# Two PSUM banks instead of three for the latent-attention scores, the third for the dense fills

### What does this kernel compute?

```
h = rmsnorm(x); q_sb, k_sb, v_sb, c_q, c_kv, k_rope = split(h @ w_in)
# stick-breaking attention: 8 heads of 64, strictly causal
z = q k^T * scale;  a = exp(log_sigmoid(z) + suffix sums of log_sigmoid(-z));  o_sb = a v
# latent (MLA) attention: 8 heads, 64 + 32 rotary dimensions, causal softmax
s = (q_nope k_nope^T + q_rope k_rope^T) * scale;  o_mla = softmax(s) v_mla
x = x + concat(rmsnorm(o_sb), rmsnorm(o_mla)) @ w_out
u = causal_conv3(rmsnorm(x) @ w_up);  x = x + (silu(gate) * val) @ w_down     # 1024 -> 2 x 2816 -> 1024
out = rmsnorm(x)
```

### What does the change do?

In stages that are not LIGHT, an m piece's scores take bank 0 or 1 when one of them is free in the list, and banks 0 to 2 otherwise. Dense fills of these stages may take bank 2 as well, except from the second s piece of a run of s pieces to the end of that run (`held[2]`). What is computed, and the order of the steps, are unchanged; only banks, and so the waits on them, are.

```diff
-    held = {3: [], 4: [], 5: []}
+    held = {2: [], 3: [], 4: [], 5: []}
...
             if (p.typ == "m" or p.no == P - 1 or LIGHT[p.k]) and run:
+                if len(run) > 1:
+                    held[2].append((run[1][0], run[-1][1]))
                 if len(run) > 2:
                     held[3].append((run[2][0], run[-1][1]))
...
             low = [b for b in (0, 1, 2) if bk.until[b] < idx]
-            if LIGHT[stage] or (p.typ == "m" and low):
+            pair = [b for b in (0, 1) if bk.until[b] < idx]
+            if p.typ == "m" and pair and not LIGHT[stage]:
+                bank = bk.choose([0, 1], idx)
+            elif LIGHT[stage] or (p.typ == "m" and low):
                 bank = bk.choose([0, 1, 2], idx)
...
-                    db = [3, 5, 6, 7]
+                    db = [3, 5, 6, 7] if LIGHT[stage] else [2, 3, 5, 6, 7]
```

### Where does the old version spend its time?

One profiled execution on the slowest core, in us unless ns is written; L12 is line 12 of the kernel. 1 busy time (PEld: TensorE's weight loads), 2 busy tenths in 40 slices (PEclk: granted clock), 3 DMA queues, 4 the chain that ended last, 5 costly groups with the idle time before them and its releaser, 6 DMA issues.

```text
span 2518.2 us, 37429 instructions; the slowest of 8 cores (2504.2 to 2518.2 us)
## 1 busy us (share of the span) xinstructions
PE 2229.2 (89%) x10728; PEld 1006.6 (40%) x10728; DVE 1466.7 (58%) x2372; ACT 1868.7 (74%) x3640; POOL 741.5 (29%) x572
## 2 busy tenths in 40 slices
PE   4367989889999999999998999999999979999897
PEld 1123434344444444444443444444444434344343
DVE  2145646546775566655676475656576469633664
ACT  1046679768888999989487369957898869999473
POOL 3111225421343202341245223432043114320252
PEclk9678989999999999999999999999999989999899
DMA  8667789976545474445754674354643433332342
GB/s 171 201 201 220 178 205 226 222 239 190 158 140 162 146 207 142 126 128 159 240 161 133 211 224 133 127 189 152 188 144 115 144 127 108 119 112 70 117 138 89
DMA packets 180942, 406.76 MB, mean 162 GB/s; under 512 B 21248, under 2 KB 105728, under 8 KB 180736
## 3 DMA queue, kind: packets, MB, share of 16 engines
q1 hardware_dynamic: 173680, 378.67, 47.6%
q0 software_dynamic: 7056, 25.69, 6.5%
HBM read 354.99 MB, written 79.17 MB: 172 GB/s over the span
## 4 chain that ended last, share of the span: by engine, by line
PE 56%; DVE 13%; ACT 11%; issue 8%; DMA 8%; SPq 1%; POOL 1%; DVEq 0%; ACTq 0%; POOLq 0%
PE pb L56 56%; DVE yb L68 6%; ACT eb L59 3%; DMA wb<-wsl 3%; ACT yb L59 3%; ACT a_sb L59 2%; DMA gt<-pos 2%; DVE ob L68 1%; DVE lks L62 1%; DVE x L68 1%; DMA q_s<-stg 1%; DMA q_n<-stg 1%; DVE hb L68 1%; DVE yb L65 1%; ACT ml_sb L59 1%
## 5 line engine op out<-in xcount | busy, mean ns | idle before, releaser
L56 PE MATMUL pb<-hb,wsl 128*128 128x512 bf16 x3712 | 914.9, 385 | 58.4 <-DVE yb L68 33.1
L59 ACT ACTIVATE a_sb<-pb 128x512 bf16<-128x512 f32 (+2 forms) x1152 | 637.0, 587 | 170.7 <-PE pb L56 158.4
L68 DVE SCALAR_TENSOR_TENSOR yb<-pb,cf_sb,yb 128x511 f32<-128x511 f32 x704 | 525.9, 748 | 215.7 <-ACT yb L59 191.1
L62 DVE TENSOR_TENSOR lks<-lks,sp_sb 128x512 bf16<-128x512 bf16 (+2 forms) x576 | 319.3, 559 | 472.7 <-PE pb L56 463.1
L56 PEld LDWEIGHTS pb<-hb,wsl 128*128 128x128 bf16 x3712 | 355.8, 99 | 493.2 <-DVE yb L68 62.4
L56 PE MATMUL pb<-a_sb,vq 128*128 128x512 bf16 (+3 forms) x1280 | 429.1, 350 | 9.7 <-DVE ob L71 6.1
L62 POOL TENSOR_TENSOR yb<-yb 128x512 f32<-128x512 f32 x176 | 236.3, 1343 | 565.2 <-DVE yb L62 467.9
L56 PE MATMUL pb<-gt,wsl 128*128 128x512 bf16 x1408 | 356.3, 384 | 40.0 <-POOL gt L62 17.5
L59 ACT ACTIVATE e_sb<-pb 128x512 f32<-128x512 f32 (+2 forms) x576 | 336.4, 584 | 62.4 <-PE pb L56 61.5
L59 ACT ACTIVATE sp_sb<-e_sb 128x512 bf16<-128x512 f32 (+2 forms) x576 | 355.8, 618 | 28.3 <-DVE lks L62 27.7
L62 POOL TENSOR_TENSOR gt<-yb,sg 128x512 bf16<-128x512 f32 x176 | 204.9, 1164 | 299.4 <-ACT sg L59 296.9
(11 more groups left out here) (72 smaller groups left out, 2162.6 us busy)
## 6 DMA issues: line engine op xcount, KB each, us to landing
wsl<-wb SPq DMA_DIRECT2D x340, 512.0 KB, 3.8
xr<-x SPq DMA_DIRECT2D x88, 512.0 KB, 5.5
wsl<-w_all POOLq DMA_DIRECT2D x46, 512.0 KB, 10.8
wb<-wsl SPq DMA_DIRECT2D x46, 512.0 KB, 9.5
out<-x SPq DMA_DIRECT2D x32, 512.0 KB, 3.7
vq<-v_s SPq DMA_DIRECT2D x80, 192.0 KB, 3.4
vq<-v_m SPq DMA_DIRECT2D x80, 192.0 KB, 3.2
kq<-k_s SPq DMA_DIRECT2D x80, 128.0 KB, 3.1
```

The lines of the kernel that those rows point to most:

```text
L56: return self.at(self.eng.matmul(*args, **kw))
L59: return self.at(self.eng.activation(**kw))
L62: return self.at(self.eng.tensor_tensor(**kw))
L68: return self.at(self.eng.scalar_tensor_tensor(**kw))
```

### How long did it take before?

| what | value |
| --- | --- |
| two timed executions | 2531.43 and 2796.9 us, median 2664.17 us |
| profiled execution, its time | 2519.74 us |
| profiled execution, its span (slowest core) | 2518.2 us |
| the eight cores' spans | 2504.2 to 2518.2 us |
| TensorE busy | 2229.2 us, 89% |
| ScalarE busy | 1868.7 us, 74% |
| VectorE busy | 1466.7 us, 58% |
| chain that ended last, TensorE's part | 56% |
| mean granted TensorE clock, by core | 0.955 to 0.963 |

### Faster or slower?

The kernel now needs 1.4% more time.

The kernel became slower: 2555.08 us (median of 11 runs) against 2522.04 us (median of 10) for the kernel before; the ratio is 1.0142, 95% interval 1.0122 to 1.0163, about 36 us. Ratios leave out executions in which the cores of a die ran at a lower clock, such as the one of 2796.9 us that lifts the median ahead of the prediction to 2664.17 us.

The account below looks back on a forecast made before the run. TensorE and ScalarE were both taken as nearly full in long-stage latent attention. Fill gains less score waits lose 2 to 3 us in each of the two longest stretches, less elsewhere, plus bunches: about +10 us, 2537 us, range 2508 to 2585.

Parts of the forecast that it names:

- With two banks 0.1 us is left, so this rhythm just holds: Pure latent-attention runs: exponentials come every 0.50 us, scores last 0.39 us; two banks leave 0.1 us, a third gave 0.6.
- TensorE stops one piece sooner behind a bunch of dense activations; the 10.4 us of waits should about double, and half is lost, 5 us in the longest stretches: Latent attention beside dense work: scores wait for the exponential two pieces back; half of 10 us added waits is lost.
- ScalarE starves where it has no dense work queued: Beside dense quanta of about 1.02 us: two waiting exponentials cover 1.0 us, three covered 1.5; shares the 5 us loss.
- Fills gain 2 to 3 us a stretch from a fourth bank: Dense fills beside latent attention wait for a VectorE eviction one fill older; 2 to 3 us gained of 7.2 us waits.
- TensorE's idle time, 3.9 and 5.3 us, is all that could be given back: In two nearly full latent-attention stretches of 125 and 110 us, TensorE's idle time limits what better banks could gain.
- the likeliest class, within 2%: Whole kernel: the time stays within 2% of the kernel before, given a chance of 0.86.
- The way to the other side: Dense work always feeds ScalarE's queue, only eviction waits go: about 2510 us, not slower; no separate chance given.

### Why was the prediction right on the side and too small in the size?

**The main cause of the measured outcome.** A score bank is taken for a round trip of 1.08 us: score matmul, exponential on ScalarE, and the two hand-overs. Over two banks this allows a score every 0.54 us at best, where three banks let ScalarE's 0.49 us decide, and a score behind dense activations waits for the exponential two pieces back and not three. So taking the third PSUM bank from the latent-attention scores lengthens the six stretches in which the long stages run latent attention by 40.8 us (mean of eight cores), against 39.0 us in the profiled span. With the scores alone on two banks, and the fills left on their old ones, the kernel took 2560.21 us, 1.0151 of the kernel before; the whole change took 2555.08 us, 1.0142. The two-bank scores are all of the loss, in two parts: 21.2 us inside bursts of scores (rows of scores with no dense fill between), and the rest where a burst meets the fills.

**"With two banks 0.1 us is left, so this rhythm just holds": this step failed.** The prediction took 0.50 us, the pace at which exponentials follow each other, for the time that one needs (1.00 us of two pieces, less 0.50 and the score's 0.39, leaves its 0.1), and put the hand-overs at nothing. A bank is free only when its exponential has ended, and one lasts 0.59 to 0.60 us, as successive ones overlap. The round trip of a bank is 0.39 us of score, 0.04 us to the exponential's start, 0.60 us of exponential and 0.06 us to the next score: 1.08 us unrounded, or 0.54 us a piece with two banks, over the 0.49 us at which ScalarE had set the pace. Inside bursts, behind their first interval, this costs 21.2 us. With exponentials over half of the columns (0.38 us on the mean) in both kernels, this part is 0.0 us. The Trainium skill, "ScalarE: Activation LUTs", section "What ACT_TABLE_LOAD costs", states 186 ns plus 0.833 ns a column for an activation with immediate operands, and that back-to-back ones overlap by about 93 ns; for 512 columns that makes 613 ns for one and 520 ns of pace, an estimate from that page. The trace agrees within 6%: 0.60 us and 0.49 us.

**"TensorE stops one piece sooner behind a bunch of dense activations; the 10.4 us of waits should about double, and half is lost, 5 us in the longest stretches": the mechanism was right, the size was not.** Waits of score matmuls and their weight loads for exponentials rose from 52.5 to 177.9 us in the whole kernel, 3.4 times, and in the stretch where the prediction read its 10.4 us, from 10.1 to 37.2 us. At the head of a burst the score needs the exponential of a piece from before the fills, and that stands in ScalarE's queue behind the fills' own activations. In the kernel after, around one such place (start, us, engine):

```profile
2206.83 0.39 PE L56 MATMUL pb<-qmp,kq 96*128 96x512 bf16 x1
...
2207.27 1.02 PE L56 MATMUL pb<-hb,wsl 128*128 128x512 bf16 x4
2207.31 0.78 ACT L59 ACTIVATE yb<-pb,cf_sb 128x512 f32<-128x512 f32 x1
...
2207.97 2.25 ACT L59 ACTIVATE a_sb<-pb 128x512 bf16<-128x512 f32 x4
2208.13 0.38 PE L56 MATMUL pb<-qmp,kq 96*128 96x512 bf16 x1
...
2208.63 0.10 PEld L56 LDWEIGHTS pb<-qmp,kq 96*128 96x128 bf16 x1 [0.40 <-ACT a_sb L59]
```

The score of 2206.83 was done at 2207.22, but its exponential starts at 2207.97, behind a dense activation; the second score after the fills waits for its end, to 2208.63. The first interval of a burst was 0.34 us on the mean before (31.4 us for 93) and is 0.51 us now, 16.0 us in all, and the intervals with 1 to 11 fill matmuls (between two scores) add 11.9 us. The other half of this step, that ScalarE starves where it has no dense work queued, was not tested by itself: ScalarE's idle time in the six stretches rose from 45.9 to 74.0 us, which can as well follow from TensorE's waits.

**"Fills gain 2 to 3 us a stretch from a fourth bank": they gained about 1.4 us, and it was given back.** With the fourth bank the intervals with 12 and more fill matmuls are 8.3 us shorter in all six stretches. But with scores on two banks it makes no difference to the end whether fills have it: the six stretches are 646.1 us with it and 644.6 us without, since the first intervals of bursts grow from 39.0 to 47.4 us. With the bank, the clock was also at its lower level for 6.8 us per core in these stretches, without it for 3.8 us.

**"TensorE's idle time, 3.9 and 5.3 us, is all that could be given back": a misleading reading.** The same matmuls counted 2229.2 us as busy before and 2252.5 us after. A matmul of 512 columns that is followed at once by another takes 0.22 us of the row, one before a wait shows its full 0.38 us, so the first 0.16 us of each wait count as busy. Of the 40.8 us in the six stretches, some 24 us are counted as busy and some 17 us as idle (mean of eight cores), so a nearly full TensorE row did not bound what its waits could cost or give back. The Trainium skill, "Trainium Kernel Development and Optimization", section "Performance Expectations", calls matmul busy time a bad metric for how close a kernel is to roofline, because matmuls are pipelined. The trace agrees, with these 23 us.

**The sum.** Forecast were about 10 us of loss, and 2537 us; measured are 36 us by the ratio, and 2555.08 us. The range (2508 to 2585 us) and the likeliest class, within 2%, held. The term mis-sized was the scores' waiting, put at 5 us for each of the two stretches with most scores, or 2 to 3 us net of what the fills gain; these two lost 8.3 and 9.3 us net, and the other four 3 to 7 us each, where the prediction had less than 2 to 3 us. The two that it called the longest have the most scores, but at 112.8 and 88.0 us they are not the longest: two with fewer scores last 118.4 and 113.7 us. The way to the other side, scores never starving and 2510 us, did not come.

What stays open: how the 11.9 us in intervals with 1 to 11 fill matmuls divide between the two mechanisms. TensorE's idle time there at a score that waits for an exponential rose from 2.8 to 15.0 us, so it is the scores' wait and not the fills'. With halved exponentials 9.9 us of the 11.9 stay, which puts most of them with the burst starts, but no run took them alone. Up to 3.4 of the 40.8 us (an estimate) are the lower clock of 6.8 us per core, which the kernel before does not have in these stretches; no run shows what of it the waits brought about.

### What carries over to other kernels?

Count banks by the round trip, not by the pace: producer's full latency, plus consumer's full latency, plus both hand-overs, divided by the number of banks, must be under the pace of the slower engine; this is how the numbers of this kernel come out, and was measured here for two, three and four banks. Here 1.08 us over two banks is 0.54 us against 0.49 us, and that one missing bank cost 21 us even where no other work disturbed. If the consumer's queue also holds other work, the margin must cover that too, which was the other part of the loss; and a bank given to work that runs ahead of such a wait only moves the wait.

### What did the runs show of the hardware?

TensorE's clock fell inside these stretches in the kernels that waited more. With scores on four banks and fills on two, four windows of 4 us in the last stage with m scores (length; TensorE busy and matmuls first; the granted clock is the third number from the end):

```profile
2240.00:2244.00 4.00, 4.00 (x27) 2.16 (x26) 0.00 (x0) 4.00 (x10) 0.01 (x1) 1.00 0.28 83
2244.00:2248.00 4.00, 2.12 (x11) 0.79 (x9) 2.72 (x4) 3.86 (x9) 0.00 (x0) 1.00 0.66 193
2248.00:2252.00 4.00, 3.79 (x13) 1.65 (x14) 3.28 (x7) 1.85 (x4) 2.31 (x2) 0.61 0.27 103
2252.00:2256.00 4.00, 4.00 (x21) 2.01 (x20) 0.00 (x0) 3.52 (x9) 0.57 (x1) 0.96 0.04 7
```

TensorE idled for 1.9 of 4 us behind evictions, and the granted clock then fell to the lower of its two levels (1.2 of 2.4 GHz) for part of the next windows, a mean of 0.61 and 0.96. Not every such wait was followed by a fall: on the same core TensorE idled 2.3 us from 1028.95 us on, and the granted clock stayed at 1.00. In the six stretches, the time at the lower level was 0 us before the change, 6.8 us per core after it, and 30.3 us with four score banks (mean of eight cores). Over the whole span the median of a die was 0.959 to 0.960 both before and after the change, so the clock is at most a small part of this result. In the profiled run with four score banks it was 0.947 to 0.948 on four of the cores, and part of that run's 1.0277 goes with it.
